# Recurrent mixer: four-row gate products contracted over 128 partitions with zeros below

**Profiler page.** The page is one execution under the profiler, slowest core; times in us unless marked ns, Lnnn a source line. Parts: engine busy times, 40 slices in busy tenths (PEclk is TensorE's granted clock), DMA queues, the critical chain, the costliest instruction groups (busy, mean ns, idle before and its releaser), DMA issues.

```text
span 3232.6 us, 71414 instructions
## 1 busy us (share of the span) xinstructions
PE 3064.7 (95%) x26734; PEld 2867.1 (89%) x26734; DVE 1929.2 (60%) x3312; ACT 1310.0 (41%) x2281; POOL 134.0 (4%) x168
## 2 busy tenths in 40 slices
PE   7999999989999998999999999998899999999997
PEld 7999999767778988999899998987777799899996
DVE  7996454366334458995489945524653344699934
ACT  4554243244343325553345523333434433345614
POOL 0000000000330000000000000000013200000000
PEclk9999999789999999999999999987999999999998
DMA  5333231112562322333223422302035433223331
GB/s 127 95 101 108 69 92 37 29 40 62 208 234 66 85 85 66 100 95 108 76 69 103 112 85 74 85 14 55 20 107 216 175 88 101 60 79 104 101 95 53
DMA packets 443383, 297.27 MB, mean 92 GB/s; under 512 B 24328, under 2 KB 430572, under 8 KB 434986
## 3 DMA queue, kind: packets, MB, share of 16 engines
q1 hardware_dynamic: 430265, 217.05, 24.4%
q0 software_dynamic: 12928, 77.64, 6.5%
HBM read 286.44 MB, written 8.34 MB: 91 GB/s over the span
## 4 chain that ended last, share of the span: by engine, by line
PE 86%; DVE 6%; ACT 4%; issue 3%; DMA 0%; DVEq 0%; ACTq 0%; SPq 0%
PE ps L696 25%; PE ps L798 25%; PE ps L863 8%; PE ps L753 4%; PE ps L1200 3%; PE ps L1215 2%; PE ps L950 2%; PE ps L1236 2%; PE ps L1146 1%; PE ps L724 1%; PE ps L982 1%; PE ps L1218 1%; PE ps L1137 1%; PE ps L741 1%; PE ps L1124 1%
## 5 line engine op out<-in xcount | busy, mean ns | idle before, releaser
L1886 DVE TENSOR_TENSOR w_lo<-w_raw,w_hi 128x1024 fp32r<-128x1024 f32 x276 | 335.6, 1222 | 460.6 <-ACT w_hi L1426 455.7
L1426 ACT ACTIVATE w_hi<-w_raw 128x1024 fp32r<-128x1024 f32 x260 | 270.9, 1055 | 630.3 <-PE ps L696 456.5
L798 PE MATMUL ps<-t_hi,w_hi 128*128 128x268 f32 x1280 | 367.7, 287 | 4.2 <-DVE outs L2104 4.2
L798 PE MATMUL ps<-t_hi,w_lo 128*128 128x268 f32 x1280 | 369.2, 288 | 0.0
L798 PE MATMUL ps<-t_lo,w_hi 128*128 128x268 f32 x1280 | 368.4, 288 | 0.0
L798 PE MATMUL ps<-x_hi,w_hi 128*128 128x268 f32 x960 | 276.4, 288 | 12.6 <-DVE h L2039 10.9
L798 PE MATMUL ps<-x_lo,w_hi 128*128 128x268 f32 x960 | 276.5, 288 | 0.0
L798 PE MATMUL ps<-x_hi,w_lo 128*128 128x268 f32 x960 | 276.1, 288 | 0.0
L1494 ACT ACTIVATE w_hi<-q_sums 128x512 fp32r<-128x512 f32 x228 | 143.8, 631 | 262.4 <-DVE q_sums L2031 195.4
L798 PEld LDWEIGHTS ps<-t_hi,w_hi 128*128 128x128 f32 x1280 | 243.8, 190 | 4.7 <-issue 4.6
L798 PEld LDWEIGHTS ps<-t_lo,w_hi 128*128 128x128 f32 x1280 | 243.6, 190 | 0.0
(11 more groups left out here) (454 smaller groups left out, 7368.7 us busy)
## 6 DMA issues: line engine op xcount, KB each, us to landing
w_raw<-in_ffn_up SPq DMA_DIRECT2D x180, 512.0 KB, 4.2
w_raw<-in_w_in SPq DMA_DIRECT2D x72, 512.0 KB, 3.7
w_raw<-in_ffn_down SPq DMA_DIRECT2D x64, 512.0 KB, 3.9
w_raw<-in_ffn_down SPq DMA_DIRECT2D x32, 384.0 KB, 3.4
w_raw<-in_w_o SPq DMA_DIRECT2D x16, 512.0 KB, 3.8
c_smp<-in_state_C SPq DMA_DIRECT2D x16, 256.0 KB, 2.9
out_new_C_sample<-c_smp SPq DMA_DIRECT2D x16, 256.0 KB, 2.3
w_raw<-in_w_pa SPq DMA_DIRECT2D x16, 256.0 KB, 2.7
```

Source lines behind the costliest of these rows:

```text
L798: ins = mm(ps[:, bank, 0:HT], half_slot(w, r)[:, kt * P:(kt + 1) * P], xs[part][:, k0 + kt, cols], start=opened and kt == 0 and n == 0, st ...
L1426: f(w_hi[:, s, :], w_raw[:, s, :], ACT.Copy).then_inc(hi_made, 1)
L1886: v.tensor_tensor(w_lo[:, s, :], w_raw[:, s, :], w_hi[:, s, :].bitcast(F32), ALU.subtract).then_inc(lo_made, 1)
```

**Starting point.**

| | before |
|---|---|
| median time | 3237.46 us |
| profiled execution, its own time | 3234.17 us |
| span of the profiled execution | 3232.6 us |
| TensorE matmul busy | 3064.7 us (95%) |
| VectorE busy | 1929.2 us (60%) |
| ScalarE busy | 1310.0 us (41%) |
| GpSimd busy | 134.0 us (4%) |
| mean granted TensorE clock | 0.963 |
| chain that ended last | TensorE 86%, VectorE 6%, ScalarE 4% |

**Task.**

```python
def mlstm_chunk(carry, blk):
    C, n, m = carry
    q, k, v, ig, lf = blk
    L = q.shape[2]
    b = jnp.cumsum(lf, axis=-1)
    causal = jnp.tril(jnp.ones((L, L), dtype=bool))
    dmat = jnp.where(causal, b[..., :, None] - b[..., None, :] + ig[..., None, :], -jnp.inf)
    inter = b + m[..., None]
    m_row = jnp.maximum(inter, dmat.max(-1))
    s = jnp.einsum('bhtd,bhsd->bhts', q, k) * jnp.exp(dmat - m_row[..., None])
    w_prev = jnp.exp(inter - m_row)
    num = w_prev[..., None] * jnp.einsum('bhtd,bhde->bhte', q, C) + jnp.einsum('bhts,bhse->bhte', s, v)
    den = w_prev * jnp.einsum('bhtd,bhd->bht', q, n) + s.sum(-1)
    h = num / jnp.maximum(jnp.abs(den), jnp.exp(-m_row))[..., None]
    ...
```

**Patch.** One tile of 128 partitions takes the place of the three four-row tiles, and the old names become views of its first four partitions. GpSimd fills the whole tile with zeros in each layer, ahead of the first gate copy, for which ScalarE now waits. The products that spread the rows take all 128 partitions of the tile and of the identity. The column counts and the results of these products are the same.

```diff
-        row_a = place("row_a", [HA, TOK], F32, AUX + 8320)
-        row_p = place("row_p", [HA, TOK], F32, AUX + 8320 + 2144)
-        row_we = place("row_we", [HA, 2, TOK], F32, AUX + 8320 + 4288)
+        rows_all = place("rows_all", [P, 4, TOK], F32, AUX + 8320)
+        row_a, row_p, row_we = rows_all[0:HA, 0, :], rows_all[0:HA, 1, :], rows_all[0:HA, 2:4, :]
...
                 pool.wait_ge(w_used, l * B_ALL + B_IN + 4)
+                pool.wait_ge(xl_made, (l * 3 + 2) * X_TILES)
                 pool.sem_inc(waited, 1)
+                nc.gpsimd.memset(rows_all[:, :, :], 0.0)
                 nc.gpsimd.memset(pre[:, :, 0:3], 0.0)
...
-                    mm(ps[0:CH, 0, 0:HA * CH], row_a[:, sl], ident[0:HA, 0:HA].unsqueeze(2).to_broadcast([HA, HA, CH]), start=True, stop=False)
+                    mm(ps[0:CH, 0, 0:HA * CH], rows_all[:, 0, sl], ident[:, 0:HA].unsqueeze(2).to_broadcast([P, HA, CH]), start=True, stop=False)
                     for h in range(HA):
-                        mm(ps[0:CH, 0, h * CH:(h + 1) * CH], ident[0:HA, h:h + 1].to_broadcast([HA, CH]), row_p[:, sl], start=False, stop=False)
+                        mm(ps[0:CH, 0, h * CH:(h + 1) * CH], ident[:, h:h + 1].to_broadcast([P, CH]), rows_all[:, 1, sl], start=False, stop=False)
...
-                        ins = mm(ps[:, 2, h * CH:(h + 1) * CH], ident[0:HA, h:h + 1].to_broadcast([HA, P]), row_we[:, part, c * CH:(c + 1) * CH], start=True, stop=True)
+                        ins = mm(ps[:, 2, h * CH:(h + 1) * CH], ident[:, h:h + 1].to_broadcast([P, P]), rows_all[:, 2 + part, c * CH:(c + 1) * CH], start=True, stop=True)
...
-                    one_h = ident[0:HA, h:h + 1].to_broadcast([HA, P])
-                    mm(ps[:, 0, h * 24:h * 24 + 16], one_h, row_we[:, :, NP_TOK:TOK], start=True, stop=True)
-                    mm(ps[:, 0, h * 24 + 16:h * 24 + 24], one_h, row_a[:, NP_TOK:TOK], start=True, stop=True)
+                    one_h = ident[:, h:h + 1].to_broadcast([P, P])
+                    mm(ps[:, 0, h * 24:h * 24 + 16], one_h, rows_all[:, 2:4, NP_TOK:TOK], start=True, stop=True)
+                    mm(ps[:, 0, h * 24 + 16:h * 24 + 24], one_h, rows_all[:, 0, NP_TOK:TOK], start=True, stop=True)
...
                 act.wait_ge(proj_read, l * PROJ + 6 + 4)
+                act.wait_ge(pre_zeroed, l + 1)
                 f(row_p[:, :], misc[32:32 + HA, :], ACT.Copy).then_inc(gate_f, 1)
```

**Predicted.** The prediction took TensorE, busy throughout the chunk loops at a reduced clock, as the bound. Lost clock of 14.0 and 18.6 us, taken at 0.91, gave 29.7 us off 3237.5: forecast 3208 us, range 3199 to 3239.

**Outcome.** Run time went down by 1.2%.

| | before | after |
|---|---|---|
| median time (four runs each) | 3237.7 us | 3199.7 us |
| ratio after to before, 95% interval | | 0.9879 (0.9861 to 0.9898) |
| profiled execution, its span | 3232.6 us | 3198.1 us |
| TensorE matmul busy | 3064.7 us | 3029.2 us |
| mean granted clock | 0.963 | 0.972 |

A forecast was written before the change was run, and what follows sets the result against it.

The forecast's parts named there:

- That zeros count as rows: Spreading products in the chunk loops: zero rows were taken to count as rows for TensorE's clock; if not, 3237.5 us stays.
- The clock's term: Both layers' chunk loops: 14.0 and 18.6 us of lost clock, taken at 0.91, giving 29.7 us regained.
- I add nothing for their further rows: TensorE's weight loads and moving passes keep their columns; their taller rows were given no time in the sum.
- What was left out of the sum: Last chunk, idling while ScalarE and VectorE finish, and sample tokens' part, staying at clock 0.65: no gain counted.
- The feared way to slower: ScalarE's first gate copy waits for both memsets, passing 2 x 2.6 us to TensorE: 3242.7 us; chance of slower 0.07.

**Why the prediction was right in its cause and short in its sum.**

**The main cause is TensorE's clock.** In the chunk loops TensorE had no idle time, yet its granted clock averaged about 0.8 before, because the products that spread the gate rows took only four of the 128 rows. With zeros below them, so that the same products took all 128 rows, it was 1.00 in the first five chunks of both layers. Cut to 32 rows, with the same number of products and columns, it was 1.00 too, and the stretch of these five chunks fell from 77.64 and 82.32 us to 65.33 us: 29.3 us in both layers. Adding 88 unread products of 128 rows to the kernel before made it 0.45% faster (0.9955, 0.9937 to 0.9974); adding the same products with four rows made it 0.67% slower (1.0067, 1.0044 to 1.0091). Only the rows of the added products differ between these two: the five chunks took 74.63 and 79.32 us with the tall ones, at clocks of 0.95 and 0.89, and 92.91 and 92.78 us with the thin ones, at 0.72. Of the gain with the tall ones the loop accounts for 6.0 us of the 16.6 us between the profiled executions; most of the rest lies in the sample tokens' part, whose time varied between 30 and 36 us with the same four-row spreading products.

**That zeros count as rows** was the assumption the prediction had no row for. It held: the rows below the four hold nothing but zeros, and the clock was full.

**The clock's term was sized rightly.** The prediction took lost clock times length for each loop and scaled it by what one chunk of before gained over another, 29.7 us; the kernel with 32 rows, where nothing but the clock changed in the loop, gave 29.3. A kernel that already runs one of its chunks at full clock carries its own price for the rest.

**The step that failed is "I add nothing for their further rows".** The prediction put at nothing what the weight loads and products themselves gain from being taller; in the traces that was 7.8 us. In the kernel before, the weight load of a four-row group that follows 128-row products does not run under them: the load queue shows 0.19 or 0.49 us of idle time ahead of nearly every such group at full clock, with nothing that it waits for, and the group of eight takes 1.05 us on the chain where it takes 0.86 with 128 rows. The mask product behind four-row products took 0.28 us against 0.15, and the 24 dense products behind them, at full clock, 3.14 to 3.17 us against 2.99 to 3.04. The stretch of five chunks went from 65.33 us with 32 rows to 61.44 with 128, at full clock both times: 3.89 us in each layer. So the best chunk of before, 11.69 us, was not the floor; after the change a chunk takes 11.02.

With it the sum is 29.3 + 7.8 = 37.1 us, 3200.4 us; measured were 3199.7 (38.0 us less), and the ratio 0.9879 of 3237.46 us gives 3198.3, just under the range's lower end of 3199. The forecast gain was 29.5 us. In the profiled executions the five chunks gained these 37.1 us and the whole span 34.5; the other 2.6 us were lost outside of them.

**What was left out of the sum rightly.** The last chunk and the sample tokens did not gain: from the last chunk's dense products to the last spread of the sample tokens' values the second layer took 43.53 us before and 43.84 us after, and a window of 34.40 us there has a clock of 0.65 both times. The feared way to slower did not come up: the memset took 1.89 us, not the 2.6 estimated, and ended 27 us before ScalarE needed it.

The Trainium skill, "TensorE: Matmul & The Clock Gate", Part 1: The HAM clock gate, says that the chip sets the clock at one of two levels by how busy TensorE has been. The traces here fit two levels (the eight score products of a chunk take 0.62 us or 1.17 us), but by the engine's busy time alone it would have been full before: a chunk with 16.30 us of 16.30 busy had 0.69. The same page of the Trainium skill, in the table of "Why this matters for your kernels", says that a single product over 32 partitions takes as long as one over 128. The chain agrees for the products themselves (0.62 us for the eight narrow ones at 4, 32 and 128 rows), not for the step from four or 32 rows to 128 or back.

**What stays open.** How many rows between four and 32 the clock needs was not tried. One chunk of before kept the full clock with the same four-row products (the one of 11.69 us); what decides in which chunks it falls is not shown. The sample tokens' part keeps products over eight rows that the change does not touch; whether taller ones would raise its clock was not tried. Why the load does not run ahead at a change of height is not shown; the wait was there at 4, 32 and 64 rows and gone at 128. In device time the 7.8 us were not told apart: the kernels with 32 and 128 rows have ratios of 0.9902 (0.9878 to 0.9926) and 0.9879 (0.9861 to 0.9898); the 7.8 us are read from the traces.

**What to carry to other kernels.**

When TensorE is busy all the time and still slow, read the granted clock by chunk and look at how many partitions its small products contract over: a product over a few rows can be taken over more rows of zeros, with the same columns and one memset in each layer, and here 32 rows were enough for the clock. If the neighbours are 128 rows high, going to 128 also takes away the wait of the weight load at each change of height; here only the traces show that gain, not the medians. Before taking the best repetition of a loop as the floor, look in the chain for pieces in it that the change would shorten.

**What the runs showed of the hardware that was not expected.**

A change of height between products costs time: ahead of products of 4, 32 or 64 rows that follow 128-row ones the load queue idled, at full clock, for 0.19 us behind products of 128 columns and 0.49 us behind products of 352, in all 8.2 us before and 7.1 us with 32 and with 64 rows, and not at all with 128. Not every change of height costs as much: the 88-row mask product behind four-row ones took 0.28 us, behind 128-row ones 0.15. The step from four rows to 32 gave the whole clock in the first five chunks of both layers (1.00), not a part of it. The memset of 128 x 2144 took 1.89 us, less than twice the 1.237 us of 128 x 1024.
